# Conditioning chunks loaded late and the first layer norm in token chunks, in a fused decoder layer

**Profile.** How to read it: one execution, slowest core, us unless ns; L and a number is a source line. 1 busy time by engine, 2 the same in 40 slices (tenths; PEclk the granted TensorE clock), 3 DMA queues, 4 the chain that set the end, 5 groups by cost and what they waited for, 6 DMA issues and landing times.

```text
span 2273.1 us, 32817 instructions
## 1 busy us (share of the span) xinstructions
PE 2095.0 (92%) x13074; PEld 1973.3 (87%) x13074; DVE 796.7 (35%) x1328; ACT 367.1 (16%) x645; POOL 628.0 (28%) x474
## 2 busy tenths in 40 slices
PE   3899999878899999999889999699999999999996
PEld 3788888644499999999889998599999999999996
DVE  1525444553300032222621344623433233432326
ACT  1424344422111000000110201400000000000003
POOL 4321120042222323233222333323322332233223
PEclk8899999799899999999989999899999999999998
DMA  7861111147711111111111121011111111111112
GB/s 244 290 218 39 38 58 34 43 158 240 215 38 46 38 46 37 47 47 33 40 38 47 57 86 48 19 47 46 39 44 46 46 38 45 46 46 38 45 38 79
DMA packets 172993, 164.07 MB, mean 72 GB/s; under 512 B 13438, under 2 KB 136786, under 8 KB 172779
## 3 DMA queue, kind: packets, MB, share of 16 engines
q1 hardware_dynamic: 152155, 132.47, 19.0%
q0 software_dynamic: 6656, 17.08, 2.4%
q10 hardware_dynamic: 14104, 13.43, 1.9%
HBM read 149.03 MB, written 14.03 MB: 72 GB/s over the span
## 4 chain that ended last, share of the span: by engine, by line
PE 84%; DVE 7%; issue 2%; ACT 2%; SPq 2%; DMA 2%; ACTq 0%; POOLq 0%; POOL 0%; DVEq 0%
PE psA L1546 11%; PE psA L1552 11%; PE psA L1550 11%; PE psB L1552 10%; PE psB L1550 10%; PE psB L1546 10%; PE psB L1644 2%; PE psB L1647 2%; PE psB L1648 2%; PE psB L1820 2%; DMA ada<-in_ada_w 1%; PE ps L1711 1%; PE psA L1797 1%; PE ps L1786 1%; PE psA L1728 1%
## 5 line engine op out<-in xcount | busy, mean ns | idle before, releaser
L597 POOL CAST whi<-raw 128x1024 fp32r<-128x1024 f32 x139 | 147.7, 1063 | 1288.9 <-PE psA L1546 605.5
L598 POOL TENSOR_TENSOR wlo<-raw,whi 128x1024 fp32r<-128x1024 f32 x139 | 337.0, 2424 | 11.2
L1546 PE MATMUL psA<-hhi,whi 128*128 128x364 f32 x1176 | 266.0, 335 | 47.0 <-DVE hlo L1412 20.2
L1550 PE MATMUL psA<-hlo,whi 128*128 128x364 f32 x1176 | 264.0, 333 | 0.0
L1552 PE MATMUL psA<-hhi,wlo 128*128 128x364 f32 x1176 | 263.5, 333 | 0.0
L1546 PEld LDWEIGHTS psA<-hhi,whi 128*128 128x128 f32 x1176 | 207.1, 192 | 53.9 <-issue 38.5
L1552 PE MATMUL psB<-hhi,wlo 128*128 128x364 f32 x1056 | 233.3, 329 | 0.0
L1550 PE MATMUL psB<-hlo,whi 128*128 128x364 f32 x1056 | 233.2, 329 | 0.0
L1546 PE MATMUL psB<-hhi,whi 128*128 128x364 f32 x1056 | 232.2, 328 | 0.0
L1550 PEld LDWEIGHTS psA<-hlo,whi 128*128 128x128 f32 x1176 | 208.1, 192 | 0.0
L1552 PEld LDWEIGHTS psA<-hhi,wlo 128*128 128x128 f32 x1176 | 208.0, 191 | 0.0
(11 more groups left out here) (328 smaller groups left out, 3259.5 us busy)
## 6 DMA issues: line engine op xcount, KB each, us to landing
raw<-in_w_in SPq DMA_DIRECT2D x53, 512.0 KB, 3.9
ada<-in_ada_w SPq DMA_DIRECT2D x12, 2048.0 KB, 13.7
raw<-in_w_gate_up SPq DMA_DIRECT2D x44, 512.0 KB, 3.8
kpage<-in_cache_k SPq DMA_DIRECT2D x64, 256.0 KB, 3.4
vpage<-in_cache_v POOLq DMA_DIRECT2D x64, 256.0 KB, 4.0
raw<-in_w_down SPq DMA_DIRECT2D x22, 512.0 KB, 3.8
x_keep<-xt SPq DMA_DIRECT2D x1, 4368.0 KB, 18.0
xr<-x_keep ACTq DMA_DIRECT2D x8, 546.0 KB, 4.7
```

The lines of the kernel that those rows point to most:

```text
L597: link(nc.gpsimd.tensor_copy(whi[slot][:, 0:n, :], raw[slot][:, 0:n, :]))
L598: nc.gpsimd.tensor_tensor(wlo[slot][:, 0:n, :], raw[slot][:, 0:n, :], whi[slot][:, 0:n, :].bitcast(F32), ALU.subtract).then_inc(s["w_split ...
L1546: m = mm(ps[:, c, 0:CH], whi[slot][:, b, :], hi[:, k, c * CH:(c + 1) * CH], start=first, stop=False)
L1550: mm(ps[:, c, 0:CH], whi[slot][:, b, :], lo[:, k, c * CH:(c + 1) * CH], start=False, stop=False)
```

**Timings so far.**

| what | value |
|---|---|
| median of 3 runs | 2272.5 us (2266.28 to 2274.4) |
| the profiled execution: time, span | 2274.75 us, 2273.1 us |
| TensorE busy, mean granted clock | 2095.0 us (92%), 0.962 |
| VectorE, GpSimd, ScalarE busy | 796.7, 628.0, 367.1 us |
| chain that ended last | PE 84%, DVE 7%, issue 2%, ACT 2%, SPq 2%, DMA 2% |
| stretch 40 to 60 us | TensorE busy 7.54 of 20 us, granted clock 0.50 |
| stretch 1420 to 1440 us | TensorE busy 6.50 of 20 us, granted clock 0.71 |
| stretch 1330 to 1400 us | TensorE busy 70.00 of 70 us, granted clock 1.00 |
| reciprocal of 128 x 1092 in the norm | 6.98 us |

**Reference program.**

```python
def decoder_layer(x, c, conv_prev, pool_prev, k_past, v_past, lf_past, lp):
    mod = (silu(c) @ ada_w + ada_b)                      # c: 1 + 8 rows, ada_w: 1024 x 6144
    sh1, sc1, g1, sh2, sc2, g2 = split(mod, 6)
    mix = token_mixers(x * (1 + sc1) + sh1, ...)         # attention, conv and pool branches, gated, then @ w_o
    x = layer_norm(ALPHA * x + g1 * mix, ln1_g, ln1_b)
    h2 = x * (1 + sc2) + sh2
    a, b = split(h2 @ w_gate_up, 2)
    x = layer_norm(ALPHA * x + g2 * ((silu(a) * b) @ w_down), ln2_g, ln2_b)
```

**Modification.** Conditioning: four buffers take the first four chunks without a wait; chunks 4 to 11 are loaded and multiplied one in each turn of the attention and convolution branches, and what depends on them is computed behind the convolution branch. Loads: the forget and query weights go ahead of chunks 2 and 3, the paged forget loads are divided anew over three queues (scalar 2, sync 3, GpSimd 3 samples; before 1, 2 and 5). The forget and query units are multiplied together, block by block; the forget values are transposed after the key unit. `tok` and `kv` are the same buffers for every pair of heads.

Norm: `w_o` is split once into eight resident pairs and applied to columns 0:428, 428:728 and 728:1092 in turn; the norm's steps for one chunk run during the projection of the next. `x` is reloaded in two pieces into `merged` and scaled there; squares are summed on GpSimd for the first two chunks. The last third of the norm stands beside the first hidden units, whose columns 0:728 are multiplied first. The last two merged blocks are split as soon as they are there.

```diff
             ada_chunk(0)
             ada_chunk(1)
-            sp.wait_ge(s["pt_in"], 16)
-            with sp.Fori(1, 3) as b:
-                forget_loads(sp, b, s["lfq_in"])
+            wunit(0, 0, tiles(w_in, OFF_F))
+            wunit(1, 1, tiles(w_in, OFF_Q))
             ada_chunk(2)
             ada_chunk(3)
-            wunit(0, 0, tiles(w_in, OFF_F))
-            wunit(1, 1, tiles(w_in, OFF_Q))
-
+            wunit(2, 2, tiles(w_in, OFF_K))
+            sp.wait_ge(s["c_in"], 48)
+            with sp.Fori(2, 3) as b:
+                forget_loads(sp, b, s["lfq_in"])
             sp.wait_ge(s["x_dve"], 10)
             sp.wait_ge(s["x_act"], 9)
             sp.dma_start(x_keep, xt[:, :, :]).then_inc(s["x_stored"], 16)
-            wunit(2, 2, tiles(w_in, OFF_K))
-            for j in range(4, 8):
-                ada_chunk(j)
+            with sp.Fori(3, 5) as b:
+                forget_loads(sp, b, s["lfq_in"])
             wunit(3, 0, tiles(w_in, OFF_V))
...
+                    if gate < 2:
+                        sp.wait_ge(s["ada_used"], i + (4 + 4 * gate))
+                        sp.dma_start(ada_late[:, :, :], adav[:, :, bass.ds(i * 512 + (4 + 4 * gate) * 512, 512)]).then_inc(ada_in[0], 16)
...
-            gemm(0, psA, all_k, done=s["gemm_done"], ready=(s["hlo_done"], 0))
...
+            unit(U_QKV)
+            for k in range(KD):
+                pe.wait_ge(s["hlo_done"], k + 1)
+                for slot, ps, done in ((U_F, psB, "gemm_done"), (U_QKV, psA, "q_done")):
+                    for c in range(3):
...
+            def forget_transposes():
+
+                pe.wait_ge(s["z_done"], 1)
+                pe.wait_ge(s["lfp_in"], 16 * (DB - 5) * NPG)
+                pe.wait_ge(s["lfq_in"], 16 * 5 * NPG)
...
             first = qkv(0)
             for t in range(6):
                 next(first)
-            lf_transposes()
-            for j in (4, 5):
-                ada_tr(j)
-            for j in (6, 7):
-                ada_mm(j)
+            forget_transposes()
+            for t in range(13):
+                next(first, None)
...
+                        if j < 2:
+                            pe.wait_ge(ada_in[0], i * 16 + 16 * (2 + 4 * j))
+                            pe.wait_ge(s["modrow_done"], i + (4 + 4 * j))
+                            if j and not first:
+                                pe.wait_ge(s["ul_copied"], NT)
+                            for k in range(KD):
+                                for g in range(4):
+                                    m = mm(mi[0][32 * g:32 * g + 32, 0:P], ct[:, k, :], ada_late[:, k, g * P:(g + 1) * P],
+                                           start=k == 0, stop=k == KD - 1)
+                            m.then_inc(s["ada_used"], 1)
...
+        WCOL = [slice(0, 428), slice(428, 2 * CH), slice(2 * CH, T)]
+            def wo(c, k):
...
+                if n < 6:
+                    pe.wait_ge(s["mA" if n < 3 else "mB"], 12 if n < 3 else 13)
+                else:
+                    pe.wait_ge(s["wo_ev"], n - 5 if n < 2 * KD + 6 else 2 * KD + 3 * (n - 5 - 2 * KD) - 1)
...
+            def mean(c):
...
+                pe.wait_ge(s["ysum_done"], (KD - 2) * (c + 1))
...
+            def variance(c, ks=None):
...
+                if c < 2:
+                    pe.wait_ge(s["sqs_done"], (KD - 1) * (c + 1))
+                    mm(mi[1][:, 0:w], mean1[:, :], sqsum[:, 0:w], start=True, stop=True).then_inc(s["var_done"], 1)
+                    return
+                for k in ks:
+                    pe.wait_ge(s["sq_done"], 2 * KD + k + 1)
...
             for k in range(KD):
-                unit(U_WO + k)
-                pe.wait_ge(s["mB" if k else "mA"], 12)
-                if k >= 2:
-                    pe.wait_ge(s["wo_ev"], k - 1)
-                gemm((U_WO + k) % RING, GP[k % 2], all_k, done=s["gemm_done"],
-                     ready=(s["hlo_done"], KD) if k == 0 else None)
...
+                wo(0, k)
+            for c in range(2):
+                for k in range(KD):
+                    wo(c + 1, k)
+                    if k == 1:
+                        mean(c)
+                    if k == 4:
+                        variance(c)
...
+            first_hidden(0, 0, range(KD // 2))
+            mean(2)
+            first_hidden(0, 0, range(KD // 2, KD))
+            variance(2, range(2))
+            first_hidden(0, 1, range(KD // 2))
+            variance(2, range(2, 5))
+            first_hidden(0, 1, range(KD // 2, KD))
+            variance(2, range(5, KD))
+            for c in range(2):
+                first_hidden(1, c, whole)
+            for j in range(2):
+                first_hidden(j, 2, whole)
...
             for k in range(KD):
+                wo_out(0, k)
+            for c in range(2):
+                for k in range(KD):
+                    wo_out(c + 1, k)
+                    if k == 1:
+                        centre(c)
+                    if k == 4:
+                        inverse_sd(c)
+                        for j in range(2):
+                            normed(c, j)
+                    if k >= 5:
+                        for j in range(2 * k - 8, 2 * k - 6):
+                            normed(c, j)
+            centre(2)
+            inverse_sd(2)
+            for k in range(KD):
+                normed(2, k)
```

More of the change, by code:

```diff
@@ L232, in build @@
         S = Region(r_s, r_end - r_s)
-        xr = [S("xr0", [P, T]), S("xr1", [P, T])]
-        tmp = [S("tmp0", [P, T]), S("tmp1", [P, T])]
-        rstd = S("rstd", [P, T])
+        tmp = [S(f"tmp{i}", [P, 428]) for i in range(3)]
+        sq = [S("sq0", [P, 428]), S("sq1", [P, 428])]
+        sqsum, ysum, rstd = S("sqsum", [P, 428]), S("ysum", [P, 428]), S("rstd", [P, 428])
         mean1 = S("mean1", [P, P])
-        ysum = S("ysum", [P, T])
+        s64 = S("s64", [P, 2, NS])
+        S = Region(r_s + 4 * (4 * T + 16), 8 * 8 * P)
+        wo_r = [(S("wohi2", [P, 8, P], F32R), S("wolo2", [P, 8, P], F32R))]
+        R = Region(r_a, MSZ)
+        wo_r += [(R(f"wohi{i}", [P, 8, P], F32R), R(f"wolo{i}", [P, 8, P], F32R)) for i in range(4, KD)]
+        wo_w = [(whi[U_WO % RING], wlo[U_WO % RING]), (whi[(U_WO + 1) % RING], wlo[(U_WO + 1) % RING]), wo_r[0],
+                (whi[(U_WO + 2) % RING], wlo[(U_WO + 2) % RING])] + wo_r[1:]
         S = Region(r_s, r_end - r_s)
@@ L335, in y_tile, with wo_bank @@
             return mi[j][0:n, :] if t % 2 else psB[0:n, j, :]
+        WCOL = [slice(0, 428), slice(428, 2 * CH), slice(2 * CH, T)]
+        WPROMPT = [428, 2 * CH - 428, SC]
+        def wo_bank(n):
+            at = WCOL[n // KD]
+            return GP[n % 6 // 3][:, n % 3, 0:at.stop - at.start]
         def kt_group(g):
@@ L633, in attended @@
                                         ALU.subtract).then_inc(s["ol_done"], 1)
-            pool.wait_ge(s["pt_in"], 16)
-            with pool.Fori(3, DB) as b:
+            pool.wait_ge(s["c_in"], 48)
+            with pool.Fori(5, DB) as b:
                 forget_loads(pool, b, s["lfp_in"])
-            for u_ in range(U_QKV + 3):
+            for u_ in range(U_QKV + 2):
                 one(u_)
+            pool.wait_ge(s["gemm_done"], 1)
+            one(U_QKV + 2)
             for p in range(HP):
@@ L691, in _, with parts_to @@
[L691 to L695, removed]
+            def parts_to(u, hi, lo):
+                pool.wait_ge(raw_in[u % RING], 16 * (u // RING + 1))
+                link(nc.gpsimd.tensor_copy(hi[:, :, :], raw[u % RING][:, :, :]))
+                nc.gpsimd.tensor_tensor(lo[:, :, :], raw[u % RING][:, :, :], hi[:, :, :].bitcast(F32),
+                                        ALU.subtract).then_inc(s["w_split"], 1)
@@ new lines, in square_sum, with affine @@
+            def square_sum(c):
+                for k in range(1, KD):
+                    pool.wait_ge(s["sq_done"], c * KD + k + 1)
+                    if k > 1:
+                        pool.wait_ge(s["sqs_done"], c * (KD - 1) + k - 1)
+                    w = WCOL[c].stop - WCOL[c].start
+                    nc.gpsimd.tensor_tensor(sqsum[:, 0:w], sqsum[:, 0:w], sq[k % 2][:, 0:w], ALU.add).then_inc(s["sqs_done"], 1)
+            def affine(c):
+                for k in range(KD):
+                    pool.wait_ge(s["hp_done"], KD + c * KD + k + 1)
+                    if c == 2:
+                        pool.wait_ge(s["hs_done"], KD + k + 1)
+                    at = merged[:, k, WCOL[c]]
+                    nc.gpsimd.tensor_scalar(at, at, aln[:, k:k + 1], aln[:, KD + k:KD + k + 1],
+                                            ALU.mult, ALU.add).then_inc(s["xa_done"], 1)
@@ new lines, in _ @@
+            one(U_WO)
+            one(U_WO + 1)
+            parts_to(U_WO + 2, *wo_w[2])
+            pool.wait_ge(s["bA"], 12)
+            pool.wait_ge(s["bB"], 12)
+            for k in range(3, KD):
+                parts_to(U_WO + k, *wo_w[k])
+            square_sum(0)
+            affine(0)
+            square_sum(1)
```

(227 more changed lines are left out.)

267 lines of the change are left out of this document (117 added, 150 removed).

**Forecast.** The matrix engine is busy 92% of the span, so only its gaps can be taken out. Start 15, norm 36 and projection's start 5 sum to 56 us: 2272.5 becomes 2216 us, range 2194 to 2240.

**After the run.** Faster: a run takes 1.3% less time than it did.

The changed kernel took 2242.6 us (median of 4; 2239.09 to 2250.45) beside 2272.7 us for the kernel before: ratio 0.9872, 95% interval 0.985 to 0.9894. That is 30 us faster; 56 us were forecast, and the time lies above the range.

A forecast was written before the change was run, and what follows sets the result against it.

The forecast's parts named there:

- Start: Kernel start: earlier conditioning chunks and forget and query units multiplied block by block fill matrix-engine waits; net 15 us gained.
- 6 to 8 and 8 to 10 less 2: At the start: us gained by earlier chunk loads and by joined units, less 2 us charged for the sample decay chain.
- Projection's start: Output projection's beginning: drops its 4.14 us wait and some slow clock, not waiting for the last branch half; 5 us gained.
- Mean and variance matmuls: Norm statistics on the matrix engine, with the norm run in chunks: they add 5 us of cost.
- The last third of the norm: Last chunk's norm, left after the projection, beside the first hidden units: costs 6 us over 24 us of pure matmuls.
- 25 and 4 us against 24 us: Last norm chunk through its eight split blocks 25 us, then 4 us of second hidden unit, against 24 us pure matmuls.
- 47 us: Norm before the change: time lost between the mean's matmuls and the second hidden unit, with 2 us of mean before.
- The strongest way to slower: Statistics matmuls delay the projection about 12 us at six places, forget chain stalls 10 us: gain gone, 2285 us.

**Why the prediction missed: the gain's places were right, two terms in the output projection and the norm were not.**

The kernel gained 30 us (ratio 0.9872), where 56 us were forecast, range 2194 to 2240 us. In the two traces the start gives 12.6 us, the norm 29 us, and the projection's start takes 8 us back. The main cause of the gain is the norm run in token chunks beside the projection: with only the start changed the kernel took 2262.8 us, so 20 of the 30 us come from projection and norm together.

- **Start: 15 us net forecast, 12.6 us in the traces, 9 us when timed alone.** (Its terms as written, 6 to 8 and 8 to 10 less 2, have their middle at 14.) The issuing order and the four buffers bring the first split block 10.7 us earlier, where 6 to 8 us were forecast. Joining the forget and query units was taken for 8 to 10 us; with the two units one after the other the query unit ended only 3 us later. The forecast let the interleaving fill all of the 10.6 us that TensorE waited for split input, but 6.2 us of them stood before the first block, where there was nothing to interleave. The waits were also partly VectorE's being slowed, as far as the traces tell; no run takes this apart. Before, the first low part took 3.19 us beside GpSimd's weight split, after, each takes 1.30 us, and GpSimd, with fewer page loads to issue, has finished its splits at 52.4 us, before the first of them. Of 32.0 us gained by the first attention transposes, 17.6 us come back in the two branches, 2.2 us for each of the eight deferred chunks. That these chunks' matmuls would only move was right.
- **Projection's start: 5 us gain forecast, 8 us lost. This step failed in its direction.** It said that the first accumulation no longer waits for the last branch half and drops the 4.14 us wait. In its place TensorE waited 6.3 and 4.0 us, because VectorE's work is exposed in the new first unit, and slowed there. Before, TensorE took a block of input in 1.5 us (nine matmuls of 364 columns, a unit of 12.0 us), slower than or level with VectorE's 1.3 to 1.6 us for a low part, so eight low parts hid behind one unit. In chunks the first unit is 4.7 us and takes a block in 0.6 us, and VectorE has about 16 us of uncontended work for it (eight low parts, two branch sums). And the change sets GpSimd to split the resident weights in just these us: the first six low parts then last 2.13 us each on average, where one alone lasts 1.3 us. The first chunk lost 14.0 us, the whole projection before 6.2 us. With GpSimd held back until the last low part was written, 3.3 us were lost and the kernel took 2235.2 us. So the short first unit by itself cost nothing: without GpSimd beside VectorE the step would have gained 2.9 us (6.2 less 3.3), where 5 us were forecast. With VectorE's order changed instead, so that TensorE starts at once, 14.6 us were lost and it took 2245.4 us. So contention between VectorE and GpSimd, not the order of the queue, is the cause of the loss, 10.7 us of the 14.0 us.
- **Mean and variance matmuls: 5 us forecast, 14.2 us in the trace. The mis-sized term.** Chunks 2 and 3 of the projection last 5.4 us over their matmuls, and statistics inside the first hidden unit take 8.8 us more. Of the 14.2 us, 4.4 us are waits (1.55, 1.57 and 1.26 us) and 9.8 us the sixteen products themselves. The trace before had the price: 48 of these plain float32 instructions took 16.5 us, two for one product of 364 columns, 0.69 us, where a product of split parts takes 0.167 us. Sixteen products at that price are 11 us, over twice the 5 us. This is read from the traces; no run left the statistics out.

```profile
1408.38 16.46 PE L1907 MATMUL psB<-tmp,mean 128*128 128x364 f32 x48 [2.62 <-ACT tmp L988]
```

- **The last third of the norm: 6 us forecast, 6.6 us in the trace** (15.4 us over 24.0 us, less the 8.8 us above). The blocks come every 1.54 us, forecast 1.5 us. (The forecast's own terms, 25 and 4 us against 24 us, give 5, not 6; and its 47 us for what the norm lost before are 47.7 us by its terms and 49.9 us in the trace, counted from the projection's end to the end of the second hidden unit.)
- **The sum.** 12.6 − 7.8 + 49.9 − 5.4 − 15.4 = 33.9 us, the difference of the two traced spans (33.8 us). Of the 22 us that are missing from the 56 us, the projection's start accounts for 13 and the mean and variance matmuls for 9; the other terms nearly cancel.
- **The strongest way to slower did not come.** It feared about 12 us at each of six mean and variance matmuls; the longest such wait is 1.6 us. (Six times 12 us and the 10 us feared for the forget chain, on top of 2216 us, would have been 2298 us, not the 2285 us that it named.) The forget chain stalled nothing that shows: attention's first transposes wait 2.5 us, before 2.8 us.

What is not settled: the attention and sample stages end at times some us apart in kernels with the same instructions up to there (439 to 447 us for the prompt's attention, at granted clocks between 0.78 and 0.85 in the stretch from 400 to 500 us). The cause was not tested. It bounds how well 9 us and 13 us, or 3 us and 8 us, can be told apart.

**What to carry to other kernels.**

When a stage is cut into chunks, its first accumulation becomes short, and a producer that used to hide behind the long one is exposed. By itself that cost nothing here (3.3 us lost, 6.2 us before); it cost 14.0 us once another engine slowed the producer. So compare the consumer's time per block before and after the cut with the producer's, and ask what else the change sets to work in the same microseconds. Work that is moved to GpSimd is not free where VectorE is the bound: here 0.8 us were added on average to each of VectorE's subtractions, and one wait instruction that held GpSimd back recovered 10.7 us of that stretch. Price small matmuls of statistics by their own row in the profile, as a plain float32 product cost about four times one of split parts (0.69 and 0.167 us for 364 columns).

**What the runs showed of the hardware.**

- The slowing depends on the operands: with both inputs in SBUF VectorE's 128x1092 instructions went from 1.30 to 2.12 us beside GpSimd (up to 3.49 us), with one input in PSUM they stayed at 1.28 us, and GpSimd's cast went from 1.04 to 2.11 us.
- Matmuls of split parts cost in proportion to their columns: three at 364 columns start every 0.50 us, at 428 columns one starts every 0.195 us, at 300 columns every 0.138 us, all 0.46 ns a column. The narrow chunk lost nothing by its width.
- After the 6.3 us wait at the projection's start TensorE's granted clock fell (0.50 from 1292.0 to 1296.4 us): the 428-column matmuls started every 0.356 us for the next 4 us, then every 0.196 us. These are the two levels of 1.2 and 2.4 GHz. The wait cost its own length and about 2 us more. Behind the 4.0 us wait they again started every 0.356 us, for 3.5 us. With waits of 1.6 and 1.7 us in their place the granted clock of the stretch was 1.00.
